# A two-layer attention and expert block on one core: a written list of attention items, packed small inputs, an earlier opening of layer 1, routing from raw rows

## The chip, the cores and the metric

The kernel runs on one core of one Trainium2 chip. The metric is device time in microseconds of one execution. Engines: TensorE (PE), VectorE (DVE), ScalarE (ACT), GpSimd (POOL) and SyncE (SP, which issues the large DMAs).

## What is computed

A residual stream of 256 rows by 1024 (fp32) goes through two layers. Each layer normalises the rows and multiplies them by one input matrix of 2472 columns. From its columns come three kinds of attention: a sparse one (4 heads; an index of 8 heads scores the keys and each row keeps its best 64), a differential one (4 heads, two softmax maps subtracted) and a latent one (8 heads, queries and keys expanded from normalised low-rank columns). Their outputs are joined and multiplied by an output matrix. Then layer 0 has a dense feed-forward stage, layer 1 a mixture of 8 experts of which each row uses 2:

```python
for layer in range(DEPTH):
    h = h + hybrid_mixer(rms_norm(h, attn_norm[layer]), ...)
    hn = rms_norm(h, ffn_norm[layer])
    if layer % 2 == 0:
        h = h + swiglu(hn, dense_w_gate[j], dense_w_up[j], dense_w_down[j])
    else:
        h = h + moe_ffn(hn, moe_router[j], ...)
return rms_norm(h, final_norm)
```

Keys are masked in chunks of 64. Attention shapes are small (128 rows by up to 256 keys); the weights are large (some 427 MB are read).

## The kernel before

Rows are two tiles (t = 0, 1) of 128. Weights come through a ring of three 16 KB-a-partition slots. The large products (input columns, output matrix, feed-forward) are made of three products of a split: ACT copies a part of a weight slot (two of eight row blocks) to a rounded `w_hi`, DVE subtracts to get `w_lo` (`split_hi` L1085, `split_lo` L1388), and PE does hi x hi, lo x hi, hi x lo (`part_product`, L765). Seven part buffers go round; a part is freed when its products are done (`part_free`). A part is ready when DVE's `lo_done` has reached it, in order.

Inside attention every engine walks the same list `ORDER[layer]`, made by `attention_order` (L36), and does what an item asks of it. All engines run their items in program order, so the list sets the order on each engine's queue. The items:

- N1, N2: mean and norm of a tile (ACT squares, DVE mean, POOL root, DVE norm). X: transposes of the normed rows (PE), evacuated as hi (ACT) and lo (DVE).
- PC, PI, PK, PA, PB: the five groups of input columns, 24 products a tile each (latent; index queries; index key and a part of the differential; sparse; differential). CT, QC, KV, MQ, MK expand the latent columns to queries and keys and transpose them. IT, KIT, AT, BT transpose the others. POOL does the rotary turns.
- U.n: unit n, two heads' logits on PE, then the maximum on DVE and the exponent on ACT; for an index unit a relu on ACT and a weighted sum on DVE. CB: reciprocal and combination (DVE). TP: transposes of the probabilities, evacuated by DVE for the latent units, else by ACT. O: product with the values, evacuated by DVE.
- D1, D2: norm of the differential outputs. OT: transposes of the joined outputs. WO: output product and its addition to `h` (DVE). NF1, NF2, XF: the norm and transposes for the feed-forward stage.

In the list of before, all projections come first, then the index units, then differential, latent and sparse units; the top-8 rounds of the index (`select_round`) are put one behind each TP or O; weight splits hang on items by the table `SPLIT_AT`; the four WO come last. `begin` gives each job of PE one of four banks in the order of the list and waits until the job four back is evacuated.

The dense stage (`dense`) is 7 chunks of 512 columns; its last down product is done per tile. Layer 1's attention starts after it. After layer 1's attention PE multiplies the transposed normed rows with the router (RT, L752), DVE picks two experts for both tiles at once (`route`), PE counts positions (POS, L1068 to L1072), and `experts` gathers each expert's rows by a selection product (`expert_rows`, L984) and runs 8 experts in a loop.

At the start SP loads x and the column groups in the order PC, PI, PK, PA, PB, then the latent expansion, then the output matrix; ACT issues ten small DMAs (positions, gains as broadcast rows, frequencies, lambdas).

Of the kernel before, what the change touches and what calls it, by code (L numbers as in the profile page):

```python
# [14 lines left out]
P = 128  # L15
# [15 lines left out]
PARTS = 7  # L31
WBANKS = 4


def attention_order(layer, n_tiles, idx_units, units):

    T = range(n_tiles)
    if layer == 0:
        order = [(name, t) for name in ("N1", "N2") for t in T]
        order += [("X", t, i) for t in T for i in range(2)] + [("PC", t) for t in T]
    else:

        order = [("N1", 0), ("N2", 0), ("X", 0, 0), ("X", 0, 1), ("N1", 1), ("N2", 1), ("PC", 0),
                 ("X", 1, 0), ("X", 1, 1), ("PC", 1)]
    order += [(name, t) for name in ("PI", "C2", "PK") for t in T]  # L50
    order += [("CT", t) for t in T] + [("PA", t) for t in T]
    order += [(name, t) for t in T for name in ("IT", "KIT")]
    order += [("PB", 0), ("U", 0), ("U", 1), ("U", 2), ("PB", 1), ("U", 3), ("U", 4), ("U", 5)]
    order += [("QC", 0, 0), ("QC", 0, 1), ("U", 6), ("U", 7), ("KV", 0, 0), ("KV", 0, 1)]
    order += [("BT", t) for t in T]
    n0, n1 = idx_units, idx_units + units
    fills = {
        n0 + 3: [(name, 0, i) for name in ("MQ", "MK") for i in range(2)],
        n0 + 4: [(name, 1, i) for name in ("QC", "KV") for i in range(2)],
        n0 + 7: [(name, 1, i) for name in ("MQ", "MK") for i in range(2)],  # L60
        n0 + 8: [("D1", 0)], n0 + 10: [("D2", 0), ("AT", 0)], n0 + 11: [("AT", 1)],
        n0 + 12: [("D1", 1)], n0 + 14: [("D2", 1)],
    }
    for n in range(n0, n1 + 3):
        order += fills.get(n, [])
        if n0 <= n - 2 < n1:
            order.append(("CB", n - 2))
        if n < n1:
            order.append(("U", n))
        if n0 <= n - 2 < n1:  # L70
            order.append(("TP", n - 2))
        if n0 <= n - 3:
            order.append(("O", n - 3))
        if n == n1 + 1:
            order += [("OT", 0, 0), ("OT", 0, 1)]
# [6 lines left out]
def hybrid_block(nc, a, out):  # L82
# [64 lines left out]
    for layer in range(DEPTH):  # L147
        for c in PROJ:
            USE[(layer, c)] = len(USE)
# [20 lines left out]
    with ctx:  # L170
# [1186 lines left out]
        def _(dve):  # L1357
# [327 lines left out]
            def experts(half):  # L1685
# [71 lines left out]
                if half == 0:  # L1757
                    gates()
# [97 lines left out]
```

## Time and profile before

| | us |
|---|---|
| runs shown | 1674.35, 1678.57, 1679.5 (median 1678.57) |
| profiled execution | 1676.76 |
| its span, first to last instruction | 1675.0 |
| PE busy | 1596.9 (95%) |
| DVE busy | 1271.3 (76%) |
| ACT busy | 1034.2 (62%) |

The table gives busy time over the whole span. The page's slices and the stretches further down show where it falls; a matmul's record is longer than its share of the pipeline, so the busy time of a dense stretch equals the stretch.

### The profile page before, as it was taken

The page shows a single profiled execution, that of the slowest core. Times are in us where ns is not written, and L with a number is a line of the kernel's source. Part 1 is how long each engine was busy: PE and PEld are TensorE (multiplying, and loading weights), DVE is VectorE, ACT ScalarE, POOL GpSimd, SP SyncE. Part 2 cuts the span into 40 slices and gives each one's busy share as a digit, 9 for nine tenths or more (in the row PEclk, how much of TensorE's full clock was granted, in tenths as well). Part 3 has the DMA queues.
Part 4 walks back from the last instruction along what each step waited for, and adds up shares of the span by engine and source line. Part 5 has one row for each costly group of instructions (what it writes and reads, how often), then busy time and mean ns, then how long its engine had stood idle before and what let it go on. Part 6 is the DMA issues. An engine that isn't in the chain of part 4 may idle for free.

```text
span 1675.0 us, 20863 instructions
## 1 busy us (share of the span) xinstructions
PE 1596.9 (95%) x7246; PEld 1296.6 (77%) x7246; DVE 1271.3 (76%) x1562; ACT 1034.2 (62%) x1320; POOL 61.1 (4%) x128
## 2 busy tenths in 40 slices
PE   6979999999898998999999999999999999999996
PEld 5857788888686677888888888888888888888885
DVE  4676555555547646989989989989989989989995
ACT  4334354444334335778778778778778778778774
POOL 1400000000032000000000000000000000000000
PEclk9965999999898578999999999999999999999999
DMA  8311265455251024999999999999989999999992
GB/s 270 132 51 51 101 219 199 166 188 179 82 181 65 1 102 165 369 335 358 352 338 357 349 336 363 351 326 367 350 326 366 350 327 365 351 328 359 358 362 104
DMA packets 184456, 431.10 MB, mean 257 GB/s; under 512 B 6352, under 2 KB 13008, under 8 KB 184400
## 3 DMA queue, kind: packets, MB, share of 16 engines
q1 hardware_dynamic: 180272, 427.11, 70.2%
q10 hardware_dynamic: 4128, 3.25, 0.6%
q8 instruction: 33, 0.54, 0.1%
q14 instruction: 23, 0.19, 0.0%
HBM read 429.30 MB, written 1.05 MB: 257 GB/s over the span
## 4 chain that ended last, share of the span: by engine, by line
PE 89%; DVE 5%; ACT 3%; issue 2%; DMA 1%; DVEq 0%; POOL 0%; SPq 0%
PE pair L765 47%; PE work L765 32%; PE work L741 3%; PE work L984 2%; PE pair L741 2%; PE pair L823 1%; PE work L752 1%; PE work L893 1%; ACT w_hi L1085 1%; ACT arena L1216 1%; DMA ring<-in_w_in 1%; DVE nmax L1475 1%; DVE w_lo L1388 0%; DVE arena L1566 0%; PE work L998 0%
## 5 line engine op out<-in xcount | busy, mean ns | idle before, releaser
L1388 DVE TENSOR_TENSOR w_lo<-ring,w_hi 128x1024 fp32r<-128x1024 f32 (+2 forms) x812 | 968.7, 1214 | 254.4 <-ACT w_hi L1085 248.6
L1085 ACT ACTIVATE w_hi<-ring 128x1024 fp32r<-128x1024 f32 (+2 forms) x812 | 849.4, 1054 | 350.0 <-PE pair L765 186.6
L765 PE MATMUL pair<-w_hi,hnT_hi 128*128 128x512 f32 x1120 | 448.5, 400 | 5.1 <-DVE hnT_lo L1396 3.0
L765 PE MATMUL pair<-w_lo,hnT_hi 128*128 128x512 f32 x1120 | 442.6, 395 | 0.0
L765 PE MATMUL pair<-w_hi,hnT_lo 128*128 128x512 f32 x1120 | 442.5, 395 | 0.0
L765 PEld LDWEIGHTS pair<-w_hi,hnT_hi 128*128 128x128 f32 x1120 | 210.5, 188 | 53.5 <-DVE hnT_lo L1396 3.6
L765 PEld LDWEIGHTS pair<-w_hi,hnT_lo 128*128 128x128 f32 x1120 | 210.4, 188 | 50.9
L765 PEld LDWEIGHTS pair<-w_lo,hnT_hi 128*128 128x128 f32 x1120 | 210.6, 188 | 47.6
L765 PE MATMUL work<-w_hi,hidT_hi 128*128 128x512 f32 x552 | 219.7, 398 | 2.6 <-DVE hidT_lo L1634 1.4
L765 PE MATMUL work<-w_lo,hidT_hi 128*128 128x512 f32 x552 | 218.3, 395 | 0.0
L765 PE MATMUL work<-w_hi,hidT_lo 128*128 128x512 f32 x552 | 218.3, 395 | 0.0
L765 PEld LDWEIGHTS work<-w_hi,hidT_hi 128*128 128x128 f32 x552 | 103.7, 188 | 27.3 <-DVE hidT_lo L1634 1.7
L765 PEld LDWEIGHTS work<-w_hi,hidT_lo 128*128 128x128 f32 x552 | 103.7, 188 | 25.1
L765 PEld LDWEIGHTS work<-w_lo,hidT_hi 128*128 128x128 f32 x552 | 103.8, 188 | 24.3
L765 PE MATMUL work<-w_hi,hnT_hi 128*128 128x512 f32 (+3 forms) x224 | 85.5, 382 | 10.6 <-DVE w_lo L1388 6.1
L765 PE MATMUL work<-w_lo,hnT_hi 128*128 128x512 f32 (+3 forms) x224 | 84.2, 376 | 0.0
L765 PE MATMUL work<-w_hi,hnT_lo 128*128 128x512 f32 (+3 forms) x224 | 84.2, 376 | 0.0
L741 PE MATMUL work<-ident,arena 128*128 128x128 f32 (+1 forms) x268 | 59.1, 369 | 19.4 <-DVE arena L1566 19.4
L1216 ACT ACTIVATE arena<-pair,nmax 128x128 f32<-128x128 f32 (+1 forms) x64 | 26.3, 417 | 70.9 <-DVE nmax L1475 70.8
L823 PE MATMUL pair<-arena 64*128 64x256 f32 (+5 forms) x224 | 68.9, 460 | 0.8 <-ACT arena L1085 0.8
L741 PEld LDWEIGHTS work<-ident,arena 128*128 128x128 f32 (+1 forms) x268 | 42.7, 186 | 30.2 <-issue 28.0
L1236 ACT ACTIVATE arena<-pair 128x512 f32<-128x512 f32 x70 | 41.2, 599 | 32.4 <-PE pair L765 32.3
(177 smaller groups left out, 1111.1 us busy)
## 6 DMA issues: line engine op xcount, KB each, us to landing
ring<-in_moe_w_gate SPq DMA_DIRECT2D x56, 2048.0 KB, 8.1
ring<-in_moe_w_up SPq DMA_DIRECT2D x56, 2048.0 KB, 8.5
ring<-in_moe_w_down SPq DMA_DIRECT2D x56, 2048.0 KB, 7.9
ring<-in_dense_w_gate SPq DMA_DIRECT2D x7, 2048.0 KB, 7.8
ring<-in_dense_w_up SPq DMA_DIRECT2D x7, 2048.0 KB, 7.7
ring<-in_dense_w_down SPq DMA_DIRECT2D x7, 2048.0 KB, 7.6
ring<-in_w_in SPq DMA_DIRECT2D x4, 2048.0 KB, 8.1
ring<-in_w_out SPq DMA_DIRECT2D x4, 2048.0 KB, 8.0
```

Of the source, the lines that this page charges most:

```text
L741: last = pe.transpose(b[0:n, i * P:(i + 1) * P], src, ident[:, :])
L752: last = pe.matmul(b[:, 0:n], lhs[k], rhs[k], start=(k == 0), stop=(k == len(rhs) - 1))
L765: mm = pe.matmul(b, lhs[x_part][k + kk], w[w_part][:, kk, :], start=(first and kk == 0 and i == 0), stop=(last and kk == 1 and i == 2))
L823: last = pe.matmul(S2[:, m, 0:nk], q, k, start=True, stop=plain)
L893: last = pe.matmul(b[:, 64 * m:64 * m + 64], pt[:, n % 2, m * (t + 1) + kb, :], v, start=(kb == 0), stop=(kb == t))
L984: last = pe.matmul(x_bank[i][:, k * P:(k + 1) * P], hn[:, t, c:c + P], sel[:, t, :], start=(t == 0), stop=(t == T - 1))
L1085: return act.activation(o, i, ACT.Copy)
L1216: last = act.activation(prob[:, n % 3, m, 0:nk], src, ACT.Exp, bias=nmax[:, n, m:m + 1], accum_out=lsum[:, n, m:m + 1])
L1236: act.activation(sg[:, t, :], gate_bank[t], ACT.Silu).then_inc(silu_ready[half], 1)
L1388: dve.tensor_tensor(lo, raw, hi.bitcast(F32), ALU.subtract).then_inc(lo_done, 1)
L1475: dve.tensor_reduce(nmax[:, n, :], src, AX.X, ALU.max, negate=True).then_inc(max_ready, 1)
```

## The change

Both layers' lists are replaced by one list spelled out in the source, with the splits (SP.n), the top-8 rounds (TK.t.r), the latent mean (C1) and the angles (AN) as items of their own. Latent units come first (U.0 to U.7), index units are U.8 to U.11 and U.14 to U.17. For layer 1 the list is rearranged at its start, the first tile's opening is moved into `dense`, and the second tile's NF2 leaves the list for `route`. Slots are loaded in the order PC, PA, UP, PB, PI, PK, WO0, WO1. The last output part goes to a pair of buffers of its own, so that all eight parts of the output matrix are held at once. Small inputs are packed on the host into arrays with one contiguous row a partition. In layer 1 XF transposes the residual itself; the gain is applied on the way out, the root to the router's logits. Choice and positions are made per tile. `expert_rows` signals each half.

```diff
-def attention_order(layer, n_tiles, idx_units, units):
...
+ATTENTION = """
+N1.0 N1.1 N2.0 N2.1 X.0.0 X.0.1 SP.0 SP.1 SP.2 SP.3 X.1.0 X.1.1 SP.4 PC.0 C1.0 AN SP.5 SP.6 PC.1 C1.1 SP.7
+PA.0 C2.0 CT.0 SP.8 SP.9 KV.0.1 C2.1 PA.1 QC.0.0 CT.1 KV.0.0 SP.10 QC.0.1 SP.11 PB.0 MQ.0.1 MK.0.0 MK.0.1
+MQ.0.0 QC.1.1 KV.1.1 QC.1.0 SP.12 KV.1.0 SP.13 PB.1 U.0 MQ.1.0 MK.1.1 SP.14 SP.15 MK.1.0 SP.16 SP.17 U.1
+SP.18 MQ.1.1 CB.0 TP.0 PI.1 SP.19 PI.0 PK.0 U.2 CB.1 TP.1 PK.1 O.0 U.3 CB.2 TP.2 CB.3 O.1 U.4 IT.0 U.5 TP.3
...
+TK.1.6 SP.25 D2.0 O.21 SP.26 U.24 CB.22 CB.23 OT.0.0 O.15 OT.0.1 CB.24 O.16 TP.22 U.25 TK.1.7 TP.23 CB.25
+WO.0.0 U.26 O.22 SP.27 O.23 TP.24 U.27 CB.26 WO.0.1 O.24 TP.25 O.25 TP.26 CB.27 TP.27 D1.1 O.26 NF1.0 D2.1
+O.27 NF2.0 OT.1.1 OT.1.0 XF.0.0 WO.1.0 WO.1.1 NF1.1 NF2.1 SP.28 SP.29 SP.30 XF.0.1
+"""
...
+    if layer == 1:
+        opening = order.index(("X", 1, 1)) + 1
+        rest = [item for item in order[opening:] if item != ("AN",)]
+        first = [[("N1", t), ("N2", t), ("X", t, 0), ("X", t, 1)] for t in range(2)]
+        split = [item for item in order[:opening] if item[0] == "SP"]
+        order = first[0] + first[1][:2] + split + first[1][2:] + [item for item in rest if item not in first[1]]
+        order.remove(("NF2", 1))
...
+    LOADS = ("PC", "PA", "UP", "PB", "PI", "PK", "WO0", "WO1")
...
+    UNITS = [("mla", t, p) for t in range(T) for p in range(HC // 2)]
+    UNITS += [("idx", t, p) for t in range(T) for p in range(IDXP)]
+    UNITS[12:12] = [("diff", 0, p) for p in range(2)]
...
+    OPENED = [("N1", 0), ("N2", 0), ("X", 0, 0), ("X", 0, 1), ("SP", 0), ("SP", 1), ("SP", 2)]
...
+            if in_extra(part):
+                return [w[:, 0:2 * n].rearrange("p (k n) -> p k n", k=2) for w in (extra_hi, extra_lo)]
...
+            FREE[USE[(layer, "UP")]] = (job_done, 1 + max(n for key, n in JOB.items() if key[:2] in ((layer, "QC"), (layer, "KV"))))
...
-                    if (layer, c) == (0, "PI"):
-                        sp.wait_ge(loaded_small, 16 * 6)
...
 (tensor)
+            def transpose_residual(item):
+                _, t, i = item
+                b = begin((1, *item))
+                pe.wait_ge(residual_ready, norm_count(("ffn", 1), t) - T)
+                transposes(b, cols(h, t, 4 * i, 4)).then_inc(job_done, 1)
...
+                                if (t, i) == (1, 3):
+                                    for half in range(2):
+                                        transpose_rows(1, ("X", 0, half))
                                 part_ready(part + i)
...
-                    last.then_inc(xt_done[half], 1)
+                        last.then_inc(xt_done[half], 1)
...
-                pe.wait_ge(xT_ready[half], 2)
-                columns(part0, 0, [lhs], gate_bank)
+                for i in range(4):
+                    if i % 2 == 0:
+                        pe.wait_ge(xT_ready[half], 1 + i // 2)
+                    part_ready(part0 + i)
+                    part_product(part0 + i, 2 * i, lhs, gate_bank[0], i == 0, i == 3).then_inc(part_used, 1)
...
-                        transpose_rows(1, ("XF", 1, i))
+                        transpose_residual(("XF", 1, i))
...
+            pe.wait_ge(chosen_ready, 2)
+            pe.matmul(b[:, E:2 * E], before[:, :], chosen[:, 1, :], start=False, stop=True).then_inc(job_done, 1)
+            b = begin(("CNT",))
...
 (scalar)
-            act.dma_start(freq[:, :], row(a["rope_freq"], NF)).then_inc(loaded_small, 16)
...
+            load_gain(("attn", 0))
+            act.dma_start(setup, a["setup"]).then_inc(loaded_small, 16)
             load_layer_gains(0)
...
-                    elif name == "TP" and UNITS[item[1]][0] != "mla":
+                    elif name == "TP":
...
+                    if j == NCH:
+                        for n in range(3):
+                            split_hi(LAYER_PART[1] + n)
+                        squares(("attn", 1), 0)
+                        for half in range(2):
+                            turn_evac((1, "X", 0, half), ("X", 0, half))
...
 (vector)
+                dve.wait_ge(loaded_router, 16 * 2)
+                dve.tensor_tensor(hnT[:, 4 * i:4 * i + 4, t * P:(t + 1) * P],
+                                  b[:, :].rearrange("p (k s) -> p k s", k=4),
+                                  gain_cols[:, 4 * i:4 * i + 4].unsqueeze(2).to_broadcast([P, 4, P]), ALU.mult) \
+                    .then_inc(out_of(key), 1)
...
+                                if (t, c) == (1, 0):
+                                    for half in range(2):
+                                        turn_evac((1, "X", 0, half), ("X", 0, half))
                             dve.wait_ge(dense_added, 4 * (NCH - 1) + 2 * (t + 1))
                             dve.sem_inc(residual_ready, 1)
+                            if t == 0:
+                                mean(("attn", 1), 0)
+                                norm(("attn", 1), 0).then_inc(normed, 1)
...
                     if t == 1:
+                        dve.wait_ge(residual_ready, norm_count(("ffn", 1), 1) - T)
+                        turn_evac((1, "XF", 1, 0), ("XF", 1, 0))
+                        mean(("ffn", 1), 1)
                         turn_evac((1, "XF", 1, 1), ("XF", 1, 1))
+                        norm(("ffn", 1), 1).then_inc(normed, 1)
                     b = job(dve, ("RT", t))
+                    dve.tensor_scalar(lg[:, t, :], b[:, 0:E], stat[:, norm_count(("ffn", 1), t) - 1, 0:1], None, ALU.mult) \
+                        .then_inc(out_of(("RT", t)), 1)
+                    emptied(dve, ("RT", t))
+                    link(dve.max(top[:, t, :], lg[:, t, :]))
...
```

## Rows read from the trace of the kernel before

**Rows 1.** The page's busy time, its granted clock in 40 slices, its first costliest group.

```profile
PE 1596.9 (95%) x7246; PEld 1296.6 (77%) x7246; DVE 1271.3 (76%) x1562; ACT 1034.2 (62%) x1320; POOL 61.1 (4%) x128
...
PEclk9965999999898578999999999999999999999999
...
L1388 DVE TENSOR_TENSOR w_lo<-ring,w_hi 128x1024 fp32r<-128x1024 f32 (+2 forms) x812 | 968.7, 1214 | 254.4 <-ACT w_hi L1085 248.6
```

**Rows 2.** Stretches: length, busy us (instructions) by engine, granted clock, DMA share, GB/s.

```profile
0.00:17.94 17.94, 3.58 (x16) 3.21 (x17) 5.37 (x8) 6.76 (x10) 3.40 (x14) 1.00 0.69 205
17.94:79.30 61.36, 58.21 (x297) 50.06 (x297) 35.58 (x78) 27.58 (x52) 17.88 (x38) 0.97 0.61 215
79.30:120.00 40.70, 31.45 (x140) 22.52 (x140) 30.30 (x96) 14.74 (x55) 6.54 (x11) 0.69 0.15 52
120.00:150.00 30.00, 29.34 (x110) 21.80 (x110) 19.09 (x54) 10.72 (x36) 1.01 (x1) 0.50 0.01 1
150.00:173.34 23.34, 19.72 (x89) 16.99 (x89) 13.12 (x27) 10.86 (x27) 0.00 (x0) 0.57 0.25 90
173.34:195.73 22.39, 22.39 (x99) 18.00 (x98) 9.33 (x11) 5.75 (x8) 0.56 (x1) 1.00 0.28 95
195.73:206.31 10.58, 7.58 (x42) 5.93 (x39) 9.15 (x11) 7.00 (x10) 0.56 (x1) 1.00 0.33 114
206.31:443.60 237.29, 236.13 (x1040) 190.58 (x1040) 127.55 (x132) 97.78 (x108) 0.00 (x0) 1.00 0.50 180
443.60:461.88 18.28, 10.07 (x40) 9.20 (x41) 13.38 (x16) 10.33 (x18) 1.10 (x2) 0.72 0.27 86
461.88:606.85 144.97, 130.02 (x607) 104.32 (x608) 86.95 (x225) 56.09 (x153) 25.59 (x50) 0.76 0.24 86
...
629.24:651.79 22.55, 15.64 (x90) 14.65 (x88) 12.64 (x32) 7.31 (x11) 2.46 (x5) 0.70 0.31 117
651.79:1675.00 1023.21, 1010.40 (x4592) 821.32 (x4592) 899.53 (x864) 773.52 (x828) 1.48 (x4) 1.00 0.92 337
```

**Rows 3.** ACT's timeline at the start: start us, length us, instruction, [idle before, releaser].

```profile
0.81 0.47 ACTq L1131 DMA_DIRECT2D arena<-in_positions  x1
...
6.61 1.34 ACTq L1097 DMA_DIRECT2D sgain<-in_diff_subln  x1
7.99 1.28 ACT L1107 ACT_TABLE_LOAD   x1 [7.99 <-issue]
9.28 1.06 ACT L1107 ACTIVATE hn<-h 128x1024 f32<-128x1024 f32 x1
...
15.84 3.26 ACT L1085 ACTIVATE w_hi<-ring 128x832 fp32r<-128x832 f32 x4 [0.24 <-DMA ring<-in_w_in]
```

**Rows 4.** DMA issues: KB each, median us from issue to landing.

```profile
ring<-in_w_in SPq DMA_DIRECT2D x2, 1312.0 KB, 8.9
...
h<-in_x SPq DMA_DIRECT2D x2, 512.0 KB, 5.2
```

**Rows 5.** The chain that ended last, from dense to layer 1: start, us, what.

```profile
444.71 0.56 POOL stat L638
...
445.29 1.29 DVE hn L1380
...
451.29 7.26 PE work L765 x24
```

**Rows 6.** PE's timeline in the same stretch: eight transposes each, at low and full clock.

```profile
446.72 1.94 PE L741 MATMUL work<-ident,hn 128*128 128x128 f32 x8 [3.13 <-DVE hn L1380]
...
458.38 1.03 PE L741 MATMUL work<-ident,hn 128*128 128x128 f32 x8
```

**Rows 7.** The chain in the routing stretch: second router product, first position product, row selection.

```profile
635.91 3.56 PE work L752 x16
...
640.88 0.56 PE work L1068 x2
...
644.09 5.64 PE work L984 x32
```

More of the change, by code:

```diff
@@ L31 @@
 PARTS = 7
+EXTRA_AT = 896 + 1536 + 1536 + 1600 + 1024 + 1024 + 768 + 256 + 1024
 WBANKS = 4
-def attention_order(layer, n_tiles, idx_units, units):
[L42 to L75, printed above, removed]
-    order += [("OT", 1, 0), ("OT", 1, 1), ("WO", 0, 0), ("WO", 1, 0),
-              ("WO", 0, 1), ("NF1", 0), ("NF2", 0), ("WO", 1, 1), ("XF", 0, 0), ("XF", 0, 1),
-              ("NF1", 1), ("NF2", 1)]
@@ L1061, in _ @@
                     emptied(pe, (1, "XF", t, i))
-                product(b, E, [hnT[:, k, tile(t)] for k in range(KT)], [router[:, k, :] for k in range(KT)]) \
+                product(b, E, [hnT[:, k, tile(t)] for k in range(KT)], [router[:, k * E:(k + 1) * E] for k in range(KT)]) \
                     .then_inc(job_done, 1)
@@ L1114, in split_hi @@
                     arrived(act, use, rounds)
-                if part >= PARTS:
+                if part >= PARTS and not in_extra(part):
                     part_free(act, part - PARTS, shift)
@@ L1224, in attention @@
                             .then_inc(out_of(key), 1)
[L1225 to L1228 removed]
+                    elif name == "SP":
+                        split_hi(LAYER_PART[layer] + item[1])
             def silu(half, step, t, used):
@@ L1482, in attention @@
             def attention(layer):
-                rounds = []
-                for item in ORDER[layer]:
+                for item in LATER[layer]:
                     name, key = item[0], (layer, *item)
@@ L1489, in attention @@
                         norm(("attn", layer), item[1]).then_inc(normed, 1)
-                    elif name == "NF1":
+                    elif name == "NF1" and (layer, item[1]) != (1, 1):
                         mean(("ffn", layer), item[1])
@@ L1552, in attention @@
                             index_unit(layer, n)
-                            if UNITS[n][2] == IDXP - 1:
-                                rounds += [(UNITS[n][1], r) for r in range(TOPK // 8)]
                         else:
@@ L1668, in dense @@
                     if j == NCH:
+                        for n in range(3):
+                            split_lo(LAYER_PART[1] + n)
                         for t in range(T):
```

342 lines of the change are left out of this document (171 added, 171 removed).

## The prediction

> **What bounds the kernel now.** I read the page first, for shares: TensorE (PE) is busy 95% of the span, and its granted clock is full except in two places [rows 1]. Then I cut the span into stages, which is the view that decides here [rows 2]. Two stages are out of reach: the dense stage (236.13 of 237.29 us busy, clock 1.00) and the experts (1010.40 of 1023.21 us). They stay as they are. What is left is 17.94 us before the first product, 177.8 us of attention in layer 0 (17.94 to 195.73), 10.58 us from there to the dense stage's second tile, 18.28 us from dense to layer 1, its 167.4 us of attention (461.88 to 629.24) and 22.55 us of routing. The reader should see two things in these rows. First, PE waits inside attention: busy falls short of the stretch by 3.15 + 9.25 + 0.66 + 3.62 = 16.7 us in layer 0, and by 144.97 - 130.02 = 15.0 us in layer 1. Second, from about 80 us to 173 us it is at low clock, and from 120 to 150 us it is busy 29.34 of 30 us at clock 0.50 (1.2 GHz). There PE is the bound, at half speed. DVE is next: 30.30 + 19.09 + 13.12 = 62.5 us in the 94 us from 79.3 to 173.34.
>
> All sums are made against the profiled execution, 1676.76 us with a span of 1675.0; the median shown, 1678.57, is 1.8 us above it. 0.3% (5 us) is about what a measurement can tell from no change.
>
> **Packed inputs, new load order: -2.9 us.** ACT issues ten DMAs until 7.95 us and loads a function table (1.28) before it squares at 9.28 us [rows 3]. Three DMAs of about 0.5 us remain, so ACT is ready at some 3.6 us, and the first square waits for x, which lands 5.2 us after its issue at 0.81 [rows 4]: about 6.1, plus the semaphore. That is 2.9 us earlier. It counts in full only if PC's weights also come earlier: their arrival at 15.8 us releases the first w_hi [rows 3]. Fewer small packets should help, but no row shows how much. Bounds: 0 (same arrival) to -5 (arrival no longer matters). I take -2.9, the gain of the engine that the rows do show; ahead of PC's weights lie only x and one gain, 512 KB each. The new order of slots puts PK's load behind the last KV product; it takes 8.9 us [rows 4], and beside it run PB.1, PI.1 and PI.0 on PE, 5.6 us each, so I cost it at nothing (without that cover: up to 9 us a layer). The angles and their two table loads move one tile later, still ahead of a split that PE needs: nothing gained.
>
> **The list of items.** No unit of arithmetic goes. All five projections, QC/KV and MQ/MK now come before unit 3, the index units and the top-8 rounds are spread between units, tile 0's output product (WO.0) moves ahead of the last units, and the mla copies of TP (DVE, about 0.4 to 0.7 us, 8 of them) move to ACT, which has slack. Two effects:
> - Work moved out of the slow stretch. Eight transposes cost 1.94 us at low and 1.03 us at full clock [rows 6]. MQ/MK's 32 and the second QC/KV move next to dense products: 32 x 0.11 = -3.6 and some -1 us; three units, their transposes and outputs: -3; against it index units and IT/KIT move into the slow stretch (+3.5), and WO.0 starts cold, as PC.0 of layer 1 does, 7.26 us [rows 5] instead of 9.3/2 = 4.65 (+2.6, of which the units behind it give back part). I take -2.5 a layer (bounds +3 and -8).
> - Waits of PE. Nothing is known but the old wait, 16.7 and 15.0 us. Lower bound of what is left 0; upper bound above the old value, say 25, because DVE's 62.5 us plus the 8 us of index work come in the same stretch in program order. The new list has more kinds of work to put between a unit and its transposes, and PE's part of this stretch (about 70 us at low clock, plus 11.2 for WO.0) is more than DVE's 70. I take half of the old wait: -8.4 and -7.5.
> Together -10.9 in layer 0 and -10.0 in layer 1.
>
> One rule of the Trainium skill bears on this. The rows say that a PE busy for 30 us ran at half clock [rows 2]. The page "TensorE: Matmul & The Clock Gate" (Part 1) says that the clock is throttled by default and that sustained activity releases it; in its Part 4 it says that transposes do not count as such activity. By the first alone, closing the gaps would put the units at full clock; the trace goes against that, and with the second. I sum with the low clock; the other is a rival below.
>
> **Opening under the last dense product: -5 us.** Now PE stops at 443.60 and goes on with PC.1 at 461.88, so PC.1 ends near 466.5. In the change tile 0's mean, root (0.56) and norm (1.29) [rows 5] run while PE does tile 1's down product, X.0's transposes go in before its last part, and the first three splits are done ahead. Then only tile 1 is late: its add 0.7 to 445.3, square 1.06, mean 0.15, root 0.6, norm 1.3 gives 448.7; X.1's transposes, then PC.0. PE has still stood 4 us, so I take PC.0 at its old 7.26 from 450.2 and PC.1's 4.65 behind it: 462.1, -4.4; with full clock -7. I take -5.
>
> **End of layer 0: +4.6 us.** What is late next. In the new list NF1.1, NF2.1, SP.28 to SP.30 and XF.0.1 stand behind the last WO in that order, on each engine. With T the end of that product (195.73 before): DVE adds to T+0.75; square, mean, root and norm of tile 1 to T+4.15; three splits, 1.2 each [rows 1] less a little overlap, to T+7.6; only then XF.0.1's evacuation, 0.7. Tile 0's gate product starts at T+8.45, and before that PE stands. DVE then does four more splits (to T+12.95) before XF.1's two evacuations, so tile 1 starts at T+15.2. Before: T+10.58 [rows 2]. Bounds 0 to +5.
>
> **Routing: +3.6 us.** The idea saves: raw rows need no norm, the position product keeps one pair of matmuls behind the choice instead of five pairs (0.43 each after the first, [rows 7]), and the rows' transfer overlaps the second half of the 5.64 us selection. From the second router product to the experts it was 651.79 - 635.91 = 15.88 [rows 2, 7]; 1.7 and 2.0 less makes 12.2. But its start is later. In layer 1 too XF.0.1 is last: behind the add (T+0.75), the square on ACT (T+2) and three splits it is evacuated at T+7.3. RT.0 stands before tile 1's transposes on PE, and PE has gone cold: 3.56 us [rows 7] to T+10.9. Transposes, the choice for tile 0 (1.2 us on DVE) and two evacuations put RT.1 at T+13.95. The experts start at T+26.15; before T+22.55. The new wait for the router and the gain columns is for DMAs issued 11 us earlier, at OT.1.1, and costs nothing. Bounds: -3 (if RT.0 runs at its warm price, about half, and splits are hidden) to +5.
>
> **Sum.** -2.9 - 10.9 - 10.0 - 5 + 4.6 + 3.6 = -20.6; 1676.8 - 20.6 = 1656 us.
>
> **Rivals.**
> - Full clock (chance 0.14). If the units run at 2.4 GHz once projections and WO.0 lie among them, the stretch is bound by DVE, some 70 us, instead of PE's 83: -13 a layer, 1656 - 26 = 1630. For it: the stretch up to 79.3 holds index units at 0.97. Against it: 29.34 of 30 us busy at 0.50. The Trainium skill speaks for it in Part 1 of "TensorE: Matmul & The Clock Gate" and against it in Part 4; the row sides with Part 4.
> - No gain from the list (0.13). The waits inside attention are those of a chain (logits, maximum, exp, combine, transpose, product) on DVE that is in order either way; both list terms fall away. 1676.8 - 2.9 - 5 + 8.2 = 1677: no change. For it: DVE's work is the same. The change not doing what it says is of this kind too: packing buys nothing if PC's arrival stays, then 1680.
> - Slower (0.12): DVE stuck behind WO.0. The adds of WO.0.0 and WO.0.1 stand in DVE's list before the maximum of U.26 and the outputs behind it. While PE does 24 matmuls (5.6 us at full clock, a quarter of 22.39), DVE waits, and later PE waits for DVE. It decides when DVE has no backlog of 5.6 us at that point. Price 2 x 5.6 a layer with no other gain: 1677 + 22.4 = 1699.
>
> **Numbers.** The forecast, 1656, has chance 0.61, with a range of its own of 1640 to 1674 (the bounds of the list's terms, which are the widest, taken at half). The full range reaches to the full-clock case and past no gain: 1630 to 1682; it leaves out the slow case and half of the fast one. Faster than 1673.5: 0.61 less its upper edge, plus 0.14: 0.74. Within 5 us: most of the no-gain case and that edge: 0.13. Slower: 0.13.
>
> **What would show it.** By stages of the new profile: first product near 15; WO's last end 14 us earlier than 195.73; clock 0.5 to 0.6 between, PE idle in attention near 8 us a layer; PE idle about 8 us before the dense stage, with DVE at w_lo and hnT_lo; first product of layer 1 near 450; routing, from WO's end to the experts, near 26 us with the second router product at T+14. I am wrong if the units' clock is near 1.0, if PE's waits in attention exceed 15 us, or if RT.0 starts soon after WO.

## The result, and the profile after

The changed kernel takes **1668.11 us** (median of four runs, 1665.61 to 1670.8) against 1678.21 in the same comparison: ratio 0.9942, 95% interval [0.9931, 0.9954], 10.1 us faster. Forecast was 1656, 22.6 us faster, with a range of 1630 to 1682. The sign and the range held; less than half of the gain came.

The profiled execution has a span of 1663.7 us, 11.3 less than the 1675.0 of before. By stages (us; the column "forecast" is the prediction's own term):

| Stage | before | after | moved | forecast |
|---|---|---|---|---|
| to the first product | 17.94 | 15.27 | -2.67 | -2.9 |
| attention, layer 0, to the end of WO | 177.79 | 171.74 | -6.05 | -10.9 |
| to the dense stage's second tile | 10.58 | 16.54 | +5.96 | +4.6 |
| dense, to its last product | 237.29 | 238.50 | +1.21 | 0 |
| to PC.1 of layer 1 | 18.28 | 11.29 | -6.99 | -5 |
| attention, layer 1, to the end of WO | 167.36 | 161.07 | -6.29 | -10.0 |
| routing, to the experts | 22.55 | 25.62 | +3.07 | +3.6 |
| experts | 1023.21 | 1023.67 | +0.46 | 0 |

The list's two terms are what failed; the rest is near. (Dense now holds the eight transposes of layer 1's X.0, 1.07 us, so that the opening is worth 5.8 with it. The input matrix has 416 + 384 + 512 + 512 + 328 = 2152 columns, not 2472.) The stretches of the new trace, which answer to [rows 2] (length, busy us by engine with instructions in brackets, granted clock, DMA share, GB/s):

```profile
0.00:15.27 15.27, 3.46 (x17) 3.18 (x17) 5.37 (x8) 6.77 (x10) 3.40 (x14) 1.00 0.89 329
15.27:80.00 64.73, 61.19 (x286) 50.28 (x287) 35.07 (x71) 28.74 (x58) 17.37 (x30) 0.95 0.52 182
80.00:100.00 20.00, 20.00 (x133) 15.97 (x131) 7.63 (x27) 9.62 (x34) 7.11 (x18) 1.00 0.30 106
100.00:120.00 20.00, 14.76 (x92) 11.29 (x92) 15.87 (x56) 9.71 (x28) 0.00 (x0) 0.82 0.01 1
120.00:151.00 31.00, 19.42 (x63) 13.22 (x64) 26.98 (x69) 13.33 (x41) 1.01 (x1) 0.50 0.19 68
151.00:175.57 24.57, 21.92 (x113) 17.27 (x113) 13.57 (x33) 8.88 (x23) 1.68 (x2) 0.94 0.24 86
...
187.01:203.55 16.54, 8.48 (x36) 6.51 (x35) 11.95 (x13) 9.34 (x12) 0.55 (x1) 0.79 0.36 127
...
508.00:578.60 70.60, 55.32 (x283) 41.28 (x283) 50.58 (x150) 32.67 (x101) 8.12 (x19) 0.70 0.17 60
...
614.41:640.03 25.62, 17.52 (x87) 16.74 (x86) 11.92 (x27) 8.58 (x11) 0.55 (x1) 0.60 0.21 68
```

Two things are to be seen. PE's waits in layer 0, the sum of length less busy up to WO, are 3.54 + 0 + 5.24 + 11.58 + 2.65 = 23.0 us; before they were 16.7, and the prediction halved them. And from 80 to 100 us PE is busy all the time at clock 1.00. Until 85.9 us the last column products (328 wide) stand between the units; from there to 106.3 us there are only the units, latent first, with PE busy 20.40 of 20.40 us, still at 1.00. Before, the latent units ran at 0.50. The groups of instructions show what that is worth. First the new kernel from 80 to 100 us (total, mean ns of one), then the old one from 120 to 150 us:

```profile
L834 PE MATMUL pair<-arena 96*128 96x256 f32 x16 | 5.2, 409 | 0.0
L745 PE MATMUL work<-ident,arena 128*128 128x128 f32 x28 | 4.9, 285 | 0.0
L907 PE MATMUL work<-arena 128*128 128x64 f32 x32 | 4.2, 270 | 0.0
```

```profile
L823 PE MATMUL pair<-arena 96*128 96x256 f32 x16 | 9.6, 701 | 0.0
L893 PE MATMUL work<-arena 128*128 128x64 f32 x38 | 8.9, 398 | 0.0
L741 PE MATMUL work<-ident,arena 128*128 128x128 f32 x28 | 8.4, 435 | 0.7 <-DVE arena L1566 0.7
```

Logits 409 instead of 701 ns, transposes 285 instead of 435, outputs 270 instead of 398. So the time in which PE is occupied in layer 0's attention fell from 177.79 - 16.7 = 161.1 to 171.74 - 23.0 = 148.7, by 12.4 us where the prediction had 2.5, and half of that went into new waits. The two longest stand in PE's timeline of the new kernel (start, length, instruction, [idle before, releaser]), ahead of the transposes of unit 12 and unit 18:

```profile
109.66 0.45 PE L745 MATMUL work<-ident,arena 128*128 128x128 f32 x1 [3.36 <-DVE arena L1576]
...
112.13 1.30 PE L745 MATMUL work<-ident,arena 128*128 128x128 f32 x5
...
116.12 0.91 PE L745 MATMUL work<-ident,arena 128*128 128x128 f32 x6
...
129.68 0.45 PE L745 MATMUL work<-ident,arena 128*128 128x128 f32 x1 [8.28 <-DVE arena L1576]
```

Behind the first of them the clock is 0.50, from 110 to 116 us. Then it is 1.00 again, from 116.2 to 119.6 us, behind six microseconds of index logits, transposes and outputs without a wait: five transposes take 1.30 us at 112.13, six take 0.91 at 116.12. In the next wait it falls, and it stays at 0.50 until 152 us, when WO.0's products have begun (150.74). DVE is busy 26.98 of the 31 us from 120 to 151.

The end of layer 0, in the chain that ended last of the new kernel (start, us, what), goes as the prediction walked it: T = 187.01, then add, square, norm, three splits, only then XF.0.1:

```profile
187.03 0.70 DVE h L1613
...
188.96 2.84 ACT w_hi L1107 x3
...
193.28 1.22 DVE w_lo L1399
194.50 0.61 DVE hnT_lo L1407
...
195.21 5.79 PE pair L769 x18
...
203.55 2.57 PE pair L769 x10
...
446.35 1.06 PE work L745 x8
447.41 7.60 PE work L769 x32
...
620.84 0.61 DVE arena L1411
...
621.59 3.55 PE work L756 x16
...
627.81 3.57 PE work L756 x16
...
634.15 5.88 PE work L1001 x32
```

The same fence shows layer 1's opening, where PC.0 (447.17 in PE's timeline, overlapping the last transposes) now starts 5.12 us behind the end of dense (442.05), with X.1's transposes at 1.06, the full-clock price of [rows 6]; and routing, where RT.0 runs cold at 3.55 as in [rows 7], from T + 7.18 (T = 614.41).

### The profile page after: what moved, and what is told of

It reads as the page before. It is cut to its first block, busy times and chain, and to the rows that moved or that the text cites. A ratio compares the mean times of both kernels' runs of the same rounds, so it can differ in the third digit from the quotient of the medians.

```text
span 1663.7 us, 20847 instructions
## 1 busy us (share of the span) xinstructions
PE 1575.3 (95%) x7246; PEld 1274.1 (77%) x7246; DVE 1264.4 (76%) x1550; ACT 1037.2 (62%) x1334; POOL 62.2 (4%) x128
## 4 chain that ended last, share of the span: by engine, by line
PE 92%; DVE 5%; ACT 2%; issue 1%; DMA 0%; DVEq 0%; POOL 0%; SPq 0%; ACTq 0%
PE pair L769 47%; PE work L769 32%; PE work L745 2%; PE pair L834 2%; PE work L1001 2%; PE pair L745 2%; PE work L756 2%; DVE w_lo L1399 1%; PE work L907 1%; DVE arena L1475 1%; DVE arena L1458 1%; ACT w_hi L1107 0%; PE work L1015 0%; DVE top L1474 0%; DMA h<-in_x 0%
## 5 line engine op out<-in xcount | busy, mean ns | idle before, releaser
L1399 DVE TENSOR_TENSOR w_lo<-ring,w_hi 128x1024 fp32r<-128x1024 f32 (+3 forms) x810 | 967.6, 1215 | 227.0 <-ACT w_hi L1107 221.3
L1107 ACT ACTIVATE w_hi<-ring 128x1024 fp32r<-128x1024 f32 (+3 forms) x810 | 846.7, 1053 | 339.7 <-PE pair L769 180.1
L769 PE MATMUL work<-w_hi,hnT_hi 128*128 128x512 f32 (+3 forms) x216 | 85.9, 398 | 6.3 <-DVE w_lo L1399 3.8
L745 PE MATMUL work<-ident,arena 128*128 128x128 f32 (+1 forms) x268 | 45.9, 301 | 24.9 <-DVE arena L1576 24.8
L834 PE MATMUL pair<-arena 64*128 64x128 f32 (+5 forms) x224 | 65.3, 444 | 2.6 <-ACT arena L1107 2.6
L1107 ACT ACTIVATE arena<-work 128x256 f32<-128x256 f32 (+5 forms) x76 | 32.4, 443 | 48.6 <-PE work L769 26.1
```

The lines of the kernel that those rows point to most:

```text
L745: last = pe.transpose(b[0:n, i * P:(i + 1) * P], src, ident[:, :])
L769: mm = pe.matmul(b, lhs[x_part][k + kk], w[w_part][:, kk, :], start=(first and kk == 0 and i == 0), stop=(last and kk == 1 and i == 2))
L834: last = pe.matmul(S2[:, m, 0:nk], q, k, start=True, stop=plain)
L1107: return act.activation(o, i, ACT.Copy)
L1399: dve.tensor_tensor(lo, raw, hi.bitcast(F32), ALU.subtract).then_inc(lo_done, 1)
```

## The experiments

Thirteen kernels were run, all against the kernel before on the same chip. The kernel before has a median between 1677.57 and 1678.44 us in these comparisons. Differences below are those of medians; where two kernels of mine are set against each other, both ratios are given.

**1. The tail's order.** XF.0.1 goes directly behind XF.0.0, and the three splits behind WO.1.0, as an order of the same items:

```
-... XF.0.0 WO.1.0 WO.1.1 NF1.1 NF2.1 SP.28 SP.29 SP.30 XF.0.1
+... XF.0.0 XF.0.1 WO.1.0 SP.28 SP.29 SP.30 WO.1.1 NF1.1 NF2.1
```

> The changed kernel with the end of the list rearranged for both layers: XF.0.1 goes directly behind XF.0.0, and SP.28 to SP.30 go between WO.1.0 and WO.1.1. Theory 1 (the tails lose because DVE's list puts three splits and one evacuation behind the last WO): from WO's end to the dense stage's second tile 16.5 us becomes 10 to 11, from WO's end to the experts 25.6 becomes 15.5 to 18; the whole 1668 becomes 1651 to 1656. Theory 2 (the tails are the chain of norm, router and choice itself, with PE at low clock): less than 4 us in all, 1664 or more.

Measured: 1652.1 us, ratio 0.9854 [0.9837, 0.987], 16.0 us less than the changed kernel. In its chain the gate product of tile 0 follows WO without a gap, tile 1's starts 9.93 us behind the end of WO (187.27), not 16.54, and in layer 1 the first router product follows WO at once, at 1.70 and not 3.55:

```profile
191.36 2.68 DVE w_lo L1399 x3
...
197.20 3.03 PE pair L769 x12
...
609.92 1.70 PE work L756 x16
...
614.11 2.62 PE work L756 x16
...
626.13 13.99 PE pair L769 x60
```

Routing takes 626.13 - 609.92 = 16.21 instead of 25.62. The two losses that the prediction read off the list were real and were an accident of its order: 6.6 us at the end of layer 0 and 9.4 in routing.

**2. The w_lo of WO moved early.** SP.20 to SP.26 go, one by one, behind U.3 to U.9, where DVE is busy 7.63 of 20 us.

```
-... U.16 SP.20 TP.15 SP.21 U.17 ... SP.26 U.24 ...
+... U.3 SP.20 CB.2 ... U.4 SP.21 IT.0 ... U.9 SP.26 TP.7 ...
```

> The changed kernel with SP.20 to SP.26 moved in the list from behind U.16 to the latent units, one behind each of U.3 to U.9. No work changes. Theory 1 (from the index units on DVE's order is the bound, and DVE stands idle beside the latent units): 7 splits of 1.2 us leave the bound stretch, PE's waits in attention fall from 23 and 19 us by 6 to 8 a layer, the whole is 1652 to 1657. Theory 2 (PE at low clock is the bound): no change, or 2 to 5 us slower, because ACT's copies now stand between the exponents of the latent units.

Measured: 1690.71 us, ratio 1.0087 [1.0065, 1.0109], 22.6 us slower than the changed kernel. Theory 2 had the sign and named the cause, but not the size; theory 1 had neither. The stretches of this run:

```profile
80.00:100.00 20.00, 15.17 (x88) 11.37 (x87) 8.20 (x17) 9.38 (x28) 8.03 (x18) 0.89 0.25 94
100.00:120.00 20.00, 16.37 (x77) 14.68 (x79) 9.82 (x23) 9.00 (x19) 0.00 (x0) 0.50 0.30 106
```

The splits on ACT and DVE now stand between a unit's maximum, exp and combination; PE waits 4.83 us between 80 and 100, and from 96 us the clock is 0.50 where the changed kernel had 1.00 and 0.82; it stays there until 164 us. The price can be read off. From 80 us to WO.0's first product PE waits as long as in the changed kernel (16.65 of 80.19 us, against 16.82 of 70.74), but it is occupied for 63.54 us instead of 53.92, at a mean clock of 0.60 instead of 0.73: 9.6 us in layer 0, of the 11.3 a layer in the medians.

**3. DVE without top-8 rounds.** The maximum and the replacement of each round are left out, so the keys of the sparse units are not selected; 12.8 us of DVE a layer are gone.

```
-                link(dve.max(top8[:, :], v))
-                link(dve.match_replace(out=v, in_to_replace=top8[:, :], in_values=v, imm_value=TAKEN))
```

> The changed kernel without the maximum and the replacement of the sixteen top-8 rounds in each layer (the mask at their end stays). Theory 1 (DVE's order is the bound behind the latent units): 5.4 + 7.4 us of DVE leave each layer; 8 to 13 us a layer, the whole 1642 to 1652. Theory 2 (PE at low clock is the bound): 0 to 3 us a layer, 1662 or more.

Measured: 1659.34 us, ratio 0.9895 [0.9879, 0.9912], 8.8 us less than the changed kernel, 4.4 a layer: between the two theories. The stretch where the waits were:

```profile
120.00:151.00 31.00, 22.74 (x70) 15.80 (x71) 21.03 (x50) 13.61 (x44) 1.01 (x1) 0.51 0.20 69
```

DVE falls from 26.98 to 21.03, PE rises only from 19.42 to 22.74, at the same low clock. DVE sets part of the time; that the chain of the units at low clock sets the rest fits, but isn't shown by this run.

**4. PE's wait filled.** Sixteen products of 512 columns, whose result isn't used, stand ahead of unit 18's transposes.

```
+                        if n in (18,):
+                            for _ in range(16):
+                                pe.matmul(b[:, :], hnT_hi[:, 0, 0:P], hnT_hi[:, 0:2, :], start=True, stop=True)
```

> The changed kernel with 16 products of 512 columns that nobody reads, put on PE ahead of TP.18, where PE waits 8.3 us for DVE in each layer. Theory 1 (DVE is the bound there, the low clock only follows from the wait): the clock from there to the output products rises from 0.50 to 0.8 or more, and the time moves by less than 2 us a layer, 1665 to 1670. Theory 2 (the low clock after the wait is what costs): 4 to 6 us a layer less, 1656 to 1660.

Measured: 1669.36 us, ratio 0.9955 [0.9938, 0.9972], the time of the changed kernel. PE's timeline and two stretches of this run:

```profile
121.35 6.42 PE L893 MATMUL work<-hnT_hi 128*128 128x512 f32 x16
129.62 0.33 PE L745 MATMUL work<-ident,arena 128*128 128x128 f32 x1 [1.85 <-DVE arena L1579]
```

```profile
120.00:130.00 10.00, 7.92 (x22) 5.92 (x23) 9.53 (x25) 2.86 (x8) 0.00 (x0) 0.66 0.09 18
130.00:151.00 21.00, 17.50 (x58) 11.76 (x59) 17.45 (x45) 10.52 (x34) 1.02 (x1) 0.50 0.24 93
```

6.42 us of added work in front of the transposes move them by nothing (129.62 against 129.68): that moment is DVE's, busy 9.53 of 10 us. Under these products the clock rises, from 126.4 to 130.0 us (0.66 in the mean of the ten), and behind PE's wait of 1.85 us it is back at 0.50; that it would stay up was wrong.

**5. The opening undone.** Layer 1's first norm, X.0 and three splits go back behind the end of dense.

```
-        LATER = [ORDER[0], [item for item in ORDER[1] if item not in OPENED]]
+        LATER = [ORDER[0], ORDER[1]]
...
```

> The opening of layer 1 under the last dense product is undone; everything else is the changed kernel. Theory 1 (the 7.05 us that this stage became shorter is the opening and counts in full): about 1675 (1673 to 1677), from the end of the last dense product to the second PC product of layer 1 some 18 us, as before the change, and layer 1's attention behind it as long as in the changed kernel. Theory 2 (the opening only moves a wait: what comes earlier is lost again inside layer 1's attention, where DVE sets the end): within 2 us of 1668.

Measured: 1673.51 us, ratio 0.9975 [0.9966, 0.9984], 5.4 us more than the changed kernel. Its chain, behind the end of dense:

```profile
446.03 1.95 PE work L745 x8
...
451.92 1.94 PE work L745 x8
453.86 14.45 PE work L769 x72
```

so PC.0 starts 10.61 us behind dense (442.90 to 453.51 in PE's timeline; PC.1 at 459.36, 16.5 behind dense and not 18), not 5.12; less the 1.07 of X.0's transposes, which the opening puts into dense, it is worth 4.4 us. From there to the end of WO layer 1 takes 168.21 us, not the 167.24 of the changed kernel, so nothing is lost again: theory 1, with less than the whole stage. The rest of the stage came with the list, which has X.1 ahead of PC.0.

**6. Seven small DMAs back on ACT's queue**, ahead of the first gain.

```
+            for part in range(7):
+                act.dma_start(kcT[:, part, 0:32], a["setup"][:, 32 * part:32 * part + 32]).then_inc(loaded_extra, 16)
             load_gain(("attn", 0))
```

> Seven small DMAs are put back on ACT's queue ahead of the first gain, so that ACT again issues ten; their data isn't used. Theory 1 (the prediction's: the start is set by when ACT is ready for the first square): the first square moves from 6.2 to about 9.3, the first product from 15.3 to about 17.9, total +2.7, about 1671. Theory 2 (the start is set by the weights' arrival and by the transfers, not by ACT's issues): first product within 0.6 us of 15.3, total within 1 us of 1668.

Measured: 1671.96 us, ratio 0.9965 [0.9953, 0.9977], 3.9 us more than the changed kernel; the first product comes at 18.02. The size is theory 1's, the path isn't. ACT squares at 7.65, before its forecast 9.3, and the chain of this run begins with the gain, issued behind the seven:

```profile
4.80 7.11 DMA gain<-in_norm_gains
...
12.02 1.30 DVE hn L1396
```

In the changed kernel the gain is issued at 0.81, and the chain begins with x, issued at 1.27 and 6.71 us under way. So x and the gain set this start. The weights, on whose arrival the prediction made its gain conditional, don't: in the kernel before PC's land 14.1 us after their issue and release the first w_hi, in the changed kernel after 11.1 us, ahead of ACT, and in this run after 10.5, with the first product at 18.02 all the same.

**7. The w_lo of WO on GpSimd**, which is idle there. The seven subtractions of SP.20 to SP.26 leave DVE, 8.5 us a layer.

```
+                        pool.wait_ge(hi_done, part + 1)
+                        pool.tensor_tensor(lo, raw, hi.bitcast(F32), ALU.subtract).then_inc(lo_done, 1)
```

> The seven w_lo of WO (SP.20 to SP.26), 7 x 1.22 = 8.5 us of DVE between 118 and 146 us in each layer, are taken from DVE and computed on GpSimd, which is idle there; no arithmetic changes. Theory 1 (DVE's throughput in program order sets the end of attention from 105 us on): the wait at TP.18 falls from 8.3 to about 4.7 us and the end of attention comes 3 to 7 us earlier in each layer, total 1655 to 1662. Theory 2 (PE at half clock is the bound there as much, and what is taken from DVE is not gained): total within 2 us of 1668. Slower if GpSimd's subtraction takes over 4.5 us each and WO then waits for it.

Measured: 1674.11 us, ratio 0.9976 [0.9968, 0.9985], 6.0 us more than the changed kernel. The timelines of GpSimd and of DVE in this run:

```profile
119.75 7.54 POOL L714 TENSOR_TENSOR w_lo<-ring,w_hi 128x1024 fp32r<-128x1024 f32 x3 [24.62 <-ACT w_hi L1114]
```

```profile
119.10 1.00 DVE L1465 SCALAR_TENSOR_TENSOR arena<-arena,wi 128x256 f32<-128x256 f32 x2
121.12 3.98 DVE L1465 SCALAR_TENSOR_TENSOR arena<-arena,wi 128x256 f32<-128x256 f32 x2 [1.01 <-ACT arena L1225]
125.13 2.28 DVE L1472 TENSOR_SCALAR arena<-arena 128x192 f32<-128x192 f32 x1
```

The same two index sums take 1.00 us before GpSimd starts and 3.98 while it subtracts; the scaling of 192 columns takes 2.28 and otherwise 0.26. The three end at 122.61, 125.09 and 127.41, each just behind one of GpSimd's subtractions (122.32, 124.81 and 127.29). The work left DVE and came back as waiting, 10.67 us ahead of unit 18's transposes instead of 8.28:

```profile
133.90 0.45 PE L752 MATMUL work<-ident,arena 128*128 128x128 f32 x1 [10.67 <-DVE arena L1583]
```

In the Trainium skill the page "SBUF — State Buffer" (section "SBUF: two separate sides") says that DVE and GpSimd share a pair of ports as an exclusive lock, which a DVE instruction needs in a two-port mode, or with two SBUF inputs beside a GpSimd instruction that reads SBUF, and which the one who starts first keeps for its whole instruction; this trace agrees.

**8. Three edits together**: the tail of run 1, the edit of run 9 and the GpSimd edit of run 7.

> Three edits together: the end of the list in the order of the run with XF.0.1 moved ahead (16 us less than the changed kernel), the second tile's XF transposes evacuated behind the first of the four splits in the dense stage instead of behind all four, and the seven w_lo of WO on GpSimd. If DVE is the bound in attention: 1652 - 2.6 (three splits of some 0.9 to 1.2 us that tile 1 of the dense stage no longer waits for) - 6 to 14 = 1636 to 1644. If only the tail's order counts: 1649 to 1650.

Measured: 1652.96 us, ratio 0.9855 [0.984, 0.987]. Run 9, which is this without GpSimd, is 4.3 us faster: again GpSimd costs.

**9. XF.1 evacuated earlier.** On top of run 1, in the dense stage, ACT and DVE do the first of four splits, then XF.1's two evacuations, then the other three.

```
-                for n in range(3, PARTS):
-                    split_lo(DENSE_PART + n)
+                split_lo(DENSE_PART + 3)
                 for i in range(2):
                     turn_evac((0, "XF", 1, i), ("XF", 1, i))
+                for n in range(4, PARTS):
+                    split_lo(DENSE_PART + n)
```

> The end of the list as in the run with XF.0.1 ahead, and in the dense stage XF.1's two transposes evacuated by ACT and DVE behind the first of the four splits instead of behind all four; no work on GpSimd. If the three splits (3 x 1.2 = 3.5 us of DVE) were what the second tile of the dense stage waited for: that tile starts at about 194.5 instead of 197.2 and the total is 1652.1 - 2.6 = 1649.5. If the same splits are late for the up product instead, 1652.

Measured: 1648.66 us, ratio 0.9831 [0.9818, 0.9844], 3.4 us less than run 1. The wait ahead of tile 1's gate product, 2.98 us in run 1, is gone: that product starts at 195.86, 7.01 us behind the end of WO instead of 9.93.

**10. Another order of the units.** Tile 0's last units go ahead of tile 1's index units, so that WO.0 runs beside tile 1's index sums and rounds. Beside the list, D1's squares go to a buffer of the rotary turns, for which DVE waits.

```
+... O.16 D2.0 SP.21 O.17 OT.0.0 OT.0.1 U.18 SP.22 U.19 SP.23 U.20 WO.0.0 BT.1 AT.1 U.21 ...
+... U.23 TK.1.2 CB.22 TP.22 TK.1.3 U.24 CB.23 TP.23 O.22 TK.1.4 WA.0.1 U.25 CB.24 TP.24 ...
```

> On top of the run before it: tile 0's last units (diff 2 and 3, dsa) go ahead of tile 1's index units, so that WO.0's 48 products stand beside tile 1's index sums and top-8 rounds on DVE, and DVE's two adds of WO.0 become items of their own further down, so that DVE doesn't stand behind those products. All work stays. Theory 1 (attention is long from 105 us on because DVE's work and WO.0's products stand one behind the other: PE idles 8 us at TP.18 while DVE computes, DVE idles 6 of 11 us while WO.0 runs): WO.0 starts at about 127 instead of 151, the wait at TP.18 is gone, and each layer's attention ends 6 to 10 us earlier, total 1630 to 1638. Theory 2 (the chain of the units at half clock sets the end, and what is moved only comes back behind WO.0): within 3 us of 1649.5.

Measured: 1684.26 us, ratio 1.0045 [1.0033, 1.0057], 35.6 us slower than run 9. WO.0 did start early, at 137.91, but the units behind it stood bare, each combination right behind the next unit's logits with little but rounds between, and from 160 to 190 us no engine is near full:

```profile
160.00:190.00 30.00, 17.29 (x65) 13.05 (x66) 17.50 (x52) 8.59 (x28) 1.57 (x2) 0.52 0.11 42
```

PE 17.29 and DVE 17.50 of 30 us, with PE waiting 1.9 to 2.9 us for DVE ahead of four transposes. My reading, which no further run tests: the chain inside a unit is hidden by other work between its steps, and WO.0 at the end of the list is such work; where it is taken away, the chain is the bound. Neither theory had that; theory 2 names the chain but not its price.

**11. Six rounds behind WO.0.** On top of run 9, TK.1.2 to TK.1.7 leave the full stretch for the time in which DVE waits for WO.0.0, whose add (WA) becomes an item of its own.

```
-... TP.23 CB.25 WO.0.0 U.26 ...
+... TP.23 CB.25 WO.0.0 TK.1.2 TK.1.3 TK.1.4 TK.1.5 TK.1.6 TK.1.7 WA.0.0 U.26 ...
```

> On top of the version of 1648.7 us: six of tile 1's top-8 rounds (TK.1.2 to TK.1.7, 6 x 0.95 = 5.7 us of DVE) move from the stretch of 123 to 151 us to behind the start of WO.0.0, where DVE was idle 6.3 of 11 us; DVE's add of WO.0.0 becomes an item of its own behind them. No work is added or left out. Theory 1 (from 105 to 151 us DVE's work in program order sets the end): WO.0.0 starts 3 to 5.7 us earlier in each layer, total 1637 to 1643. Theory 2 (the chain of the units at half clock sets it, DVE's rounds only fill its waits): within 2 us of 1648.7. Slower by some us if U.26's maximum, which needs the last round, is then late for PE.

Measured: 1644.94 us, ratio 0.9801 [0.9788, 0.9814], 3.7 us less than run 9, between the theories: 1.9 us a layer for 5.7 us of DVE. PE still waits 7.30 us ahead of unit 18, since only two of the six rounds stood there:

```profile
130.64 0.45 PE L743 MATMUL work<-ident,arena 128*128 128x128 f32 x1 [7.30 <-DVE arena L1575]
```

**12. The splits behind the units.** A seventh round is moved, and SP.20 to SP.22 stand behind U.18, U.19 and unit 19's transposes, the later ones further back.

```
-... U.16 SP.20 SP.21 U.17 AT.1 AT.0 SP.22 TK.1.0 U.18 TK.1.1 SP.23 CB.18 U.19 U.20 ...
+... U.16 U.17 AT.1 AT.0 TK.1.0 U.18 SP.20 CB.18 U.19 SP.21 U.20 ...
```

> The run before it, with a seventh round moved and the three w_lo that stand ahead of U.18's maximum and of TP.18 (SP.20 to SP.22, 3.6 us of DVE) placed one by one behind the units after it. DVE's total is the same as in the run before. Theory 1 (it is the work ahead of TP.18 on DVE that PE waits for): the wait at TP.18 falls from 8 to about 2 us, WO.0.0 starts another 2 to 4 us earlier, total 1631 to 1640. Theory 2 (only the amount of DVE work before WO.0.0 counts, not its place): within 2 us of the run before it, one round less making at most 1 us a layer.

Measured: 1655.63 us, ratio 0.9874 [0.9859, 0.9889], 10.7 us slower than run 11. An item has one place for all engines: ACT now does w_hi behind the exp, and DVE stands for it, 1.82 us at a time, with the next combination behind it. So WO.0 starts no earlier, in layer 1 129.44 us behind PC.0 against 129.01 in run 11. Most of the loss comes behind it: with the seventh round, DVE's add of WO.0.0 is done only at 163.9 us, and WO.0.1, whose bank it frees, waits for it and starts at low clock, 0.63 us a product. The first line is DVE's, the second PE's:

```profile
123.20 1.23 DVE L1398 TENSOR_TENSOR w_lo<-ring,w_hi 128x1024 fp32r<-128x1024 f32 x1 [1.82 <-ACT w_hi L1105]
```

```profile
163.98 0.58 PE L767 MATMUL work<-w_hi,hnT_hi 128*128 128x512 f32 x1 [2.88 <-DVE h L1613]
```

This tells nothing on its question, since it brought two waits of its own.

**13. w_lo with places of its own.** On top of run 11: ACT's w_hi stay, DVE's SP.20 to SP.24 become items (SL) behind the combinations of U.19 to U.21, U.22's maximum and D1.0.

```
-... CB.19 TP.18 U.21 O.18 CB.20 TP.19 SP.24 U.22 O.19 TP.20 CB.21 D1.0 U.23 ...
+... CB.19 TP.18 SL.20 U.21 O.18 CB.20 TP.19 SL.21 SP.24 U.22 SL.22 O.19 TP.20 CB.21 SL.23 D1.0 SL.24 U.23 ...
```

> On top of the run with six rounds moved behind WO.0.0 (1644.9 us): the five w_lo SP.20 to SP.24 get places of their own on DVE, one behind each of the combinations of U.19 to U.21, U.22's maximum and D1.0, while ACT's w_hi stay where they are, so that DVE waits neither for w_hi nor does U.18's chain wait for w_lo. Theory 1 (what PE waits for at TP.18 is DVE's work ahead of it in program order, 3.6 us of it w_lo): the wait falls from 7.3 to between 2 and 4 us, WO.0.0 starts 2 to 4 us earlier in each layer, total 1637 to 1641. Theory 2 (DVE's sum before WO.0.0 sets the end, its order doesn't matter): TP.18 comes earlier, but WO.0.0 starts within 1 us of before, total within 2 us of 1645.

Measured: **1639.47 us**, ratio 0.9773 [0.976, 0.9786], 5.5 us less than run 11, the fastest of all. PE's wait ahead of unit 18:

```profile
122.60 0.45 PE L743 MATMUL work<-ident,arena 128*128 128x128 f32 x1 [3.30 <-DVE arena L1575]
```

The wait at unit 18 is 3.30 us where it was 7.30, and in layer 1 WO.0 starts 125.79 us behind PC.0 instead of 129.01, as theory 1 had it, with the same work on DVE: so it was the order ahead of that point, not only the sum.

## Why the prediction was right and wrong

**Packed inputs, -2.9: right.** The first product came 2.67 us earlier, and seven DMAs put back took it to 18.02 again. The condition that the prediction set, earlier weights, was met. What it didn't see is the gain: in run 6 ACT squares early enough, and the norm waits for the gain's place in the queue.

**The list, -10.9 and -10.0: the step that failed** (-6.05 and -6.29). Both of its parts were wrong, in opposite directions.
- "Work moved out of the slow stretch", -2.5 a layer, bound -8. The time in which PE is occupied fell by 12.4 us in layer 0 and by 10.6 in layer 1. The prediction took the low clock as belonging to units: 29.34 of 30 us busy at 0.50 [rows 2]. The new trace has the same kinds of instructions, busy 20.40 of 20.40 us from 85.9 to 106.3 us, at 1.00, right behind dense products and without a wait; run 2 has them at 0.50 behind its waits. The row showed a clock that had been lost earlier, and not what those instructions do to a clock that is up.

  Nor was the old stretch at low clock "from about 80 us to 173 us": the 0.69 and 0.57 of [rows 2] are means of two levels. In narrower stretches the old clock falls to 0.50 in PE's waits of 2.23, 1.81 and 2.62 us (ahead of 86.17, 103.53 and 117.96), and is at 1.00 in between, from 95 to 101.5 and from 111.8 to 115 us, and again from 170 us, before WO's products. From 118 to 162 us PE is busy 43.34 of 44 us and the clock stays at 0.50; why it doesn't rise there no run shows.

  The rule of Part 1 of "TensorE: Matmul & The Clock Gate" in the Trainium skill, throttled by default and released by sustained activity, fits the stretch up to 106 us in the new trace, and doesn't fit these 44 us. Part 4 says that transposes don't count as busy in the same way; here they run at either level (285 and 435 ns), and the old clock is at 1.00 from 111.8 us, right behind sixteen of them (3.62 us from 108.04). The prediction weighed the two as rivals; neither alone fits the traces.
- "Waits of PE", half of 16.7 and 15.0. They became 23.0 and 0.81 + 15.28 + 3.12 = 19.2, more than before, under the bound of 25 that the prediction named. Its reason for the half was that PE's part, at low clock, would be longer than DVE's 70 us. With the clock up PE's part was shorter, and DVE's backlog came into the open: index sums, rounds and w_lo ahead of unit 18's combination. That the first error made the second is argued from this; no run separates them. Run 4 shows that DVE sets that moment, runs 3, 11 and 13 that less work ahead of it, or another order, gives time back, 1.9 to 4.4 us a layer each; run 10 suggests that the units' own chain is the next bound.

Two of the prediction's three signs of being wrong came: units at clock 1.00, and waits over 15 us. What the low clock from 110 to 151 us costs by itself wasn't separated: run 4 raised it for less than four microseconds, in a stretch that DVE held. Run 2 has a price for its own stretch, 9.6 us.

**Opening, -5: right.** With X.0's transposes the stage gained 5.8; run 5 gives 4.4 of it to the opening in the trace and 5.4 in the medians. PC.0 took 6.17 us (447.17 to 453.34), between the cold 7.26 and the 4.65 that the prediction had as its two ends: its first ten products ran at 0.55 us each, the others at 0.35.

**End of layer 0, +4.6: right in its path, short in size** (+5.96, over its bound of +5). Tile 0's gate product came at T + 8.20 (forecast 8.45), tile 1's at T + 16.54 (15.2): PE did 18 of tile 0's products ahead of XF.1's transposes, the first six at low clock. **Routing, +3.6: right** (+3.07): XF.0.1's evacuation ended at T + 7.04 (7.3), RT.0 ran cold at 3.55, RT.1 came at T + 13.4 (13.95), the experts at T + 25.62 (26.15). Run 1 took both away by order alone.

**The rivals.** "No gain from the list" and "full clock" each came half true: the clock was full for the latent units, and the waits took half of what that gave. "DVE stuck behind WO.0" wasn't a loss: DVE does wait there (busy 13.57 of 24.57 us from 151 us on), but with no backlog that PE needed; run 11 used that room.

**The range.** Its width came from bounding the list's two parts apart; they were tied together, since a faster PE waits more for the same DVE. That the total stayed inside is in part luck: in layer 0 the first part came out 9.9 us better than forecast and the second 14.7 worse, in layer 1 8.1 better and 11.7 worse.

## What to carry to other kernels

A row that shows an engine busy at low clock tells what the clock was, not what would bring it down: look at what stood ahead of the stretch, and cut a stretch of mean 0.69 finer before calling it slow. When one engine gets faster in a stretch that two share, forecast its waits anew from the other's work in program order, instead of scaling the old ones. And read the tail of a written order engine by engine: here one transposition and three splits, out of place at the end of the list, cost 16 of the 26 us that the change gives with run 1's order.

## What the runs showed of the hardware that was not expected

- **GpSimd slows DVE in SBUF.** Beside a 2.5 us subtraction on GpSimd, a DVE instruction of 0.26 us took 2.28 (run 7). An idle GpSimd is no free place for elementwise work while DVE is near its bound.
- **The first products take one of two times, in traces of the same instructions.** PC.0 starts at 15.27 in the changed kernel and 15.30 in run 5, whose layer 0 is the same; its products of 416 columns take 0.35 us in the one and 0.55 in the other for some 4 us, and what follows is 1.8 us later (PA.0's first product 24.41 against 26.25). 0.55 is what they take in layer 1 at a granted clock of 0.50 (447.17 us), but here the clock reads 1.00 in both traces. Runs 5, 7, 9 and 11 have the slow start, the other traces the fast one. Differences of 2 us between two single traces in layer 0 are of this size. One product of each, the changed kernel first:

```profile
15.72 0.35 PE L769 MATMUL work<-w_hi,hnT_lo 128*128 128x416 f32 x1
```

```profile
16.13 0.55 PE L769 MATMUL work<-w_hi,hnT_lo 128*128 128x416 f32 x1
```

- **Units at full clock for 20 us**, from 85.9 to 106.3 us, with no product wider than 256 columns among them.
- **The clock came back behind units alone**: at 116 us in the changed kernel behind six microseconds of logits, transposes and outputs, and in the kernel before at 111.8 and 170 us. From 118 to 162 us of the kernel before, busy with the same kinds, it did not.
